# Small-expert pieces one unit further to the front in the order of the transfers

## What was changed

In the order of the transfers, the four pieces of each phase follow the unit `done + 1` in place of the unit `done + 2`. The phases stay where they were on TensorE, and no engine's instructions change apart from the slots and the counts that follow from the order.

```diff
 def load_order():
 
-    order, ahead = [], {done + SPL - 1: f for f, done in PHASE_AT.values()}
+    order, ahead = [], {done + SPL - 2: f for f, done in PHASE_AT.values()}
     for a in range(STATIC):
         order.append(("A", a))
         if a in ahead:
             order += [("B", 4 * ahead[a] + i) for i in range(4)]
```

## The program it belongs to

```python
def moe_swiglu(h, w_router, wg, wu, wd):
    xt = h.reshape(-1, d)                                # 256 x 1024
    top_v, top_i = lax.top_k((xt @ w_router), TOP_K)     # 2 of 8 experts for each token
    comb = ...                                           # gates at the chosen experts, else 0
    for e in range(N_EXPERTS):
        y = y + comb[:, e:e + 1] * swiglu(xt, wg[e], wu[e], wd[e])   # 1024 -> 3584 -> 1024
```

## Baseline

| what | value |
|---|---|
| median of three runs | 1744.75 us |
| span of the profiled execution | 1742.5 us |
| PE busy over the span | 1669.5 us (96%) |
| DVE, ACT busy | 69%, 56% |
| matmuls of the small phases run | from 512.6 to about 1165 us |
| 800 to 900 us: PE busy, DMA share, rate | 94.31 us, 1.02, 393 GB/s |
| 1000 to 1100 us: PE busy, DMA share, rate | 93.48 us, 0.97, 372 GB/s |
| PE's share of the chain that ended last | 78% |
| DMA's share of that chain | 8% |

### One profiled run, no edit

One profiled execution on the slowest core, in us unless ns is written; L12 is line 12 of the kernel. 1 busy time (PEld: TensorE's weight loads), 2 busy tenths in 40 slices (PEclk: granted clock), 3 DMA queues, 4 the chain that ended last, 5 costly groups with the idle time before them and its releaser, 6 DMA issues.

```text
span 1742.5 us, 22707 instructions
## 1 busy us (share of the span) xinstructions
PE 1669.5 (96%) x8785; PEld 1336.0 (77%) x8785; DVE 1197.7 (69%) x1337; ACT 979.6 (56%) x1187; POOL 120.7 (7%) x216
## 2 busy tenths in 40 slices
PE   7999999999999999999999998999899899999998
PEld 7988888898876667667567666578688798878886
DVE  7855454688876766747667666569899787756555
ACT  5654444465756555546556555557677557654554
POOL 0000000000881000000000000000000001000000
PEclk9999999999999999999999999999999999999999
DMA  9555555554799999999999999999899635335420
GB/s 329 168 197 178 188 192 184 169 179 169 267 358 402 407 394 404 399 381 401 400 386 401 406 395 398 346 398 406 329 354 373 234 122 169 131 136 168 147 98 36
DMA packets 162873, 487.74 MB, mean 280 GB/s; under 512 B 13429, under 2 KB 14660, under 8 KB 162772
## 3 DMA queue, kind: packets, MB, share of 16 engines
q1 hardware_dynamic: 160832, 480.02, 74.4%
q0 software_dynamic: 1296, 4.72, 0.7%
q10 hardware_dynamic: 644, 1.63, 0.3%
HBM read 482.67 MB, written 3.67 MB: 279 GB/s over the span
## 4 chain that ended last, share of the span: by engine, by line
PE 78%; DVE 9%; DMA 8%; ACT 3%; issue 2%; POOL 0%; SPq 0%; DVEq 0%; POOLq 0%; ACTq 0%
PE ps L2071 66%; DVE wlo L1273 6%; PE ps L2367 4%; DMA raw<-in_moe_w_up 3%; DMA raw<-in_moe_w_down 3%; DMA raw<-in_moe_w_gate 2%; ACT whi L719 2%; PE ps L2381 1%; PE ps L2454 1%; DVE arena L1263 1%; DVE arena L1743 1%; PE ps L2215 0%; PE ps L2329 0%; PE ps L2632 0%; PE ps L2163 0%
## 5 line engine op out<-in xcount | busy, mean ns | idle before, releaser
L1273 DVE TENSOR_TENSOR wlo<-raw,whi 128x1024 fp32r<-128x1024 f32 x742 | 873.0, 1221 | 338.1 <-ACT whi L719 336.3
L719 ACT ACTIVATE whi<-raw 128x1024 fp32r<-128x1024 f32 x742 | 744.6, 1052 | 540.7 <-PE ps L2071 536.6
L2071 PE MATMUL ps<-whi,ya 128*128 128x512 f32 x1824 | 576.3, 392 | 4.4 <-DVE wlo L1273 2.7
L2071 PEld LDWEIGHTS ps<-whi,ya 128*128 128x128 f32 x1824 | 343.3, 188 | 83.6 <-issue 9.2
L2071 PE MATMUL ps<-wlo,ya 128*128 128x512 f32 x912 | 355.7, 390 | 0.0
L2071 PE MATMUL ps<-whi,yh 128*128 128x512 f32 x672 | 213.9, 394 | 3.8 <-DVE yh L1263 3.8
L2071 PEld LDWEIGHTS ps<-wlo,ya 128*128 128x128 f32 x912 | 171.8, 188 | 34.1
L2071 PE MATMUL ps<-hhi,whi 128*128 128x256 f32 x656 | 188.5, 287 | 2.6 <-DVE hlo L1335 2.2
L2071 PE MATMUL ps<-hlo,whi 128*128 128x256 f32 x656 | 185.8, 283 | 0.0
L2071 PE MATMUL ps<-hhi,wlo 128*128 128x256 f32 x656 | 185.8, 283 | 0.0
L2071 PEld LDWEIGHTS ps<-whi,yh 128*128 128x128 f32 x672 | 127.4, 190 | 35.3 <-issue 4.9
(11 more groups left out here) (415 smaller groups left out, 1320.7 us busy)
## 6 DMA issues: line engine op xcount, KB each, us to landing
raw<-in_moe_w_gate SPq DMA_DIRECT2D x112, 1024.0 KB, 7.5
raw<-in_moe_w_up SPq DMA_DIRECT2D x112, 1024.0 KB, 7.6
raw<-in_moe_w_down SPq DMA_DIRECT2D x112, 1024.0 KB, 7.8
raw<-in_even_w_in SPq DMA_DIRECT2D x21, 1024.0 KB, 5.1
raw<-in_w_in SPq DMA_DIRECT2D x20, 1024.0 KB, 5.8
raw<-in_odd_w_in SPq DMA_DIRECT2D x16, 1024.0 KB, 5.2
raw<-in_ffn_w_gate SPq DMA_DIRECT2D x14, 1024.0 KB, 5.0
raw<-in_ffn_w_up SPq DMA_DIRECT2D x14, 1024.0 KB, 5.1
```

The source lines that it names most:

```text
L719: act.activation(hi_of(u)[:, n], raw[:, k % RAW, n], ACT.Copy).then_inc(w_hi, 1)
L1273: dve.tensor_tensor(lo_of(u)[:, n], raw[:, k % RAW, n], hi_of(u)[:, n].bitcast(F32), ALU.subtract).then_inc(w_lo, 1)
L2071: ins = pe.matmul(o, s, m, start=first and n == 0, stop=last and n == 2, skip_group_check=True)
```

## Measured

The kernel now needs 1.0% less time.

The changed kernel takes 1725.96 us (median of 9 runs, 1722.95 to 1733.99) against 1744.75 us: 18.8 us less. The ratio is 0.990, with a 95% interval of 0.9882 to 0.9918. The profiled execution went from 1742.5 to 1724.7 us, so 17.8 us less. TensorE, VectorE and ScalarE execute the same instructions in the same order as before; only the queue of transfers differs.

What follows compares the result with a forecast made beforehand. It took transfers to bound the phases: about 30.7 us per period against about 29 us of matmuls plus some turns. About 40% of a 20 us cap, 8 us, came off, giving 1737 us, range 1725 to 1747 us.

Steps and rivals of the forecast that it cites:

- the pieces are what TensorE waits for, and that landing one unit earlier shortens it: First five expert jobs: TensorE waits 33.5 us in 27 waits for small pieces; each may start 2.7 us earlier.
- a rise of the transfer rate brings the gain, and caps it at 20 us: Phases' 650 us: the queue rising from 394.5 to 407 GB/s wins 20 us, capping the 33.5 us of waits.
- 40% of the cap, 8 us, is won and the rest stays as waits for other units or pieces: Small-expert phases: much waiting is real shortage of transfer rate and returns as other waits; about 8 us won, 1737 us.
- the unit behind the pieces comes too late for its split, the way to 1755 us: Six-slot ring: pieces hold four slots one unit longer, costing 0.5 us in 21 phases; slower by over 0.5%: chance 0.10.

## Afterwards

### Why the prediction had the way right and the size wrong

The prediction was 1737 us, 8 us less than before, in a range of 1725 to 1747; measured were 1725.96 us, 18.8 less, at the lower edge of the range.

**The main cause.** Before, the queue of transfers ran shallow around the small phases and so lost rate just where the core was short of it. With the pieces issued one unit earlier, a phase starts sooner and three or more transfers stay in flight: of 628 us, the time with two or fewer fell from 135.9 to 23.6 us, the rate over the fifteen slices of the phases rose from 394.5 to 403.5 GB/s on average, and TensorE's waits for small pieces fell from 33.5 to 19.6 us. These 13.9 us are most of the 17.8 us between the two profiled executions. With the new order kept, but the pieces issued no earlier than before the change, the kernel took 1739.77 us and waited 29.8 us for pieces: the new place by itself is worth 3.7 us of waits, the earlier issue 10.2. Whether the earlier issue works through the fuller queue alone was not separated; from the time spent at each depth and the rate there, the queue accounts for about 9.6 us of the 13.9 (an estimate).

**That the pieces are what TensorE waits for, and that landing one unit earlier shortens it: right.** The 27 waits became 21, and 33.5 us became 19.6. The 7.6 us that the prediction took for a piece's landing is the median of all transfers of one weight, ordinary units among them. The pieces alone took 7.2 us before and 9.4 us after, so some 2.2 us of the 2.7 us by which a piece may start earlier went into a longer queue.

**That a rise of the transfer rate brings the gain, and caps it at 20 us: it held.** The prediction set the cap at a rise from 394.5 to 407 GB/s over 650 us. The rise was to 403.5, which over 650 us makes 14.5 us (an estimate, worked out as the prediction did), and the waits for pieces fell by 13.9 us. With half the bytes of each piece fetched the old and the new order took the same, 1699.68 and 1702.60 us, without a wait for a piece; but half a piece also lands sooner, so this alone does not show that rate was short. The Trainium skill, in "DMA: Bandwidth & Descriptors", section "Specifications", gives 435 GB/s as the fabric's ceiling; the trace agrees in that the changed kernel's undisturbed stretch from 880 to 920 us lies below it, at 397 to 418 GB/s.

**That 40% of the cap, 8 us, is won and the rest stays as waits for other units or pieces: the step that failed.** About 70% was won (13.9 of 20 us). Waits for pieces did stay, 19.6 us of them, but next to nothing came back as waits for ordinary units: TensorE's wait for VectorE's half of an ordinary split is 2.7 us before and after, and its other waits for VectorE grew by 0.5 us. The 40% had no row behind it: the prediction took most of the shortage as given by the bytes. In the trace a good part of it was the queue's own: 135.9 of 628 us were spent with two or fewer transfers in flight, at 383 GB/s or less against 405, which by these rates cost about 14.7 us, and 5.2 us after the change. The trace of before held that count, and the prediction didn't take it.

**The clock: a term that was left out.** TensorE's granted clock stood below full for a little less of the run after the change: 0.94 from 1110 to 1140 us before and 1.00 after, and 8.4 against 5.1 us' worth over all such stretches behind 500 us. About 3.3 us of the 17.8 go with it. It is not one execution's chance: the mean granted clock is 0.994 in the median of the changed kernel's 9 runs, and 0.991 in 12 runs of the kernel before. In the kernel before a wait of 2.54 us for pieces, ended at 1123.94 us, came just ahead of the fall in that window; a wait of 2.24 us that ended at 901.24 us was followed by none (1.00 from 890 to 930 us). That fewer and shorter waits are why it fell less often is argued, not shown.

**That the unit behind the pieces comes too late for its split, the way to 1755 us: it did not happen with the pieces one unit further to the front.** ScalarE waits for that unit, TensorE doesn't. With the pieces two units further to the front TensorE's waits for VectorE rose from 10.7 to 18.7 us, which undid the 6.0 us saved on the pieces, and that kernel took 1733.11 us. About 5 us of the 7 us by which its execution is longer than the changed kernel's are TensorE's clock, for a reason that stays open.

### What to carry to other kernels

Where a ring of buffers feeds an engine, count the transfers in flight before calling a stretch bound by its bytes: a DMA share near 1.0 and 394 GB/s hid 136 us with too few of them, worth about 15 us, and an order that issues the late transfers sooner won most of that back without a byte less. Move a late operand forward until the waits for it are traded for waits on what now lands behind it; here one unit won 18.8 us and a second one won nothing more. To split a reordering into its place and its issue time, keep the new order and put the old wait in front of it.

### What the runs showed of the hardware

Two transfers of 1 MB in flight did not reach the full rate: 383 GB/s in the kernel before, against 405 with three and 162 with one, and 352 in the changed kernel, against 406 and 205. In both kernels the median gap between two landings from 512 to 1140 us is 2.56 us. The runs of the changed kernel differ as TensorE's mean granted clock does: it took 1722.95 to 1724.3 us at 0.995, 1731.38 at 0.990 and 1733.99 at 0.989.
